# PSUM banks in order of release, squares summed over four chunks, and first chunks side by side in an eight-core decoder trunk

### Which function is being tuned?

```python
for l in range(2):
    h = rms_norm(x, mix_norm_g[l])
    a, gl, u_pool, g_conv, g_pool = split(h @ w_in[l])     # 512, 512, 512, 1024, 1024
    yc = causal_dwconv(a * sigmoid(gl), conv_dw_w[l]) + conv_dw_b[l]   # 31 taps
    yc = silu(layer_norm(yc)) @ w_conv_out[l]
    yp = grouped(multiscale_pool(u_pool), w_pool_grp[l]) * pool_scale[l]
    x = x + (sigmoid(g_conv) * yc + sigmoid(g_pool) * yp) @ w_out[l]
    hq = rms_norm(x, xattn_norm_g[l])                      # 4 heads, 256 memory tokens
    x = x + attention(hq @ w_q[l], mem_n @ w_kv[l]) @ w_o[l]
    hf = rms_norm(x, ffn_norm_g[l])
    gate, val = split(causal_dwconv(hf @ w_up[l], ffn_dw_w[l]))   # 2816 each, 3 taps
    x = x + (gelu(gate) * val) @ w_down[l]
return rms_norm(x, final_norm_g)                           # x: (16, 2048, 1024)
```

### What does the change do?

Banks come from a queue in order of release, and a bank held for a norm goes to the end of the queue when it is released. Squares are summed over four chunks instead of two before the sum matmul, so that a half has two of these instead of four. The norm's Ln and Exp follow in the same tick as the last sum (3 instead of 4), and two chunks are applied per tick everywhere (before: one, two or four). The first chunks of some halves are made by `lead_group`, with the contraction chunk as the outer loop, so that two to four banks are filled side by side and evicted one after the other. The mixer's first GLU of s = 0 is deferred by one tick, except in the first unit, and the key blocks of the memory count half as many ticks.

```diff
--- before.py
+++ after.py
@@ -431,6 +431,21 @@
             v_ = VEC.v(c, c + 1)
             return View(v_.ap.to_broadcast([128, 128]), v_.keys)
 
+        class Banks:
+            def __init__(self, items):
+                self.free = list(items)
+
+            def next(self):
+                b = self.free.pop(0)
+                self.free.append(b)
+                return b
+
+            def take(self):
+                return self.free.pop(0)
+
+            def release(self, b):
+                self.free.append(b)
+
         class Rot:
             def __init__(self, items):
                 self.items = items
@@ -460,7 +475,7 @@
             def release(self, item):
                 self.held.discard(self.items.index(item))
 
-        P = Rot(PS)
+        P = Banks(PS)
         GBR = Rot(GB)
         TWR = Rot(TW)
         TW0 = [Buf(GBt[:, 4 * T + i * 128 * NTAP:4 * T + (i + 1) * 128 * NTAP], "GB", 2, 8 * T + i * 256 * NTAP) for i in range(3)]
@@ -606,7 +621,18 @@
                 evac(s, pss[s])
             tick()
 
-        def proj_group(items, smajor):
+        def lead_group(items, s):
+            blks = [it[0](s) if callable(it[0]) else it[0] for it in items]
+            pss = [P.next() for _ in items]
+            nk = len(items[0][3])
+            for kc in range(nk):
+                for ps, b_, (_, ncol, col0, rhs, _) in zip(pss, blks, items):
+                    MM(ps.v(), b_.v(kc * ncol + col0, kc * ncol + col0 + 128), sub(rhs[kc], s), kc == 0, kc == nk - 1)
+            for ps, it in zip(pss, items):
+                it[4](s, ps)
+                tick()
+
+        def proj_group(items, smajor, lead=(0, 0)):
             reads_h = any(it[3] is H for it in items)
             if reads_h:
                 flush_tag((0,))
@@ -619,7 +645,9 @@
             for s in range(2):
                 if s == 1 and reads_h:
                     flush()
-                for blk, ncol, col0, rhs, evac in items:
+                if lead[s]:
+                    lead_group(items[:lead[s]], s)
+                for blk, ncol, col0, rhs, evac in items[lead[s]:]:
                     b_ = blk(s) if callable(blk) else blk
                     nk = len(rhs)
                     ps = P.next()
@@ -645,10 +673,10 @@
                     reads=o.keys, dma_sem="out%d_%d" % (c, s))
                 out_tokens.append(tok)
 
-        def residual_stage(items_wo_evac, kind, gbase, apply_rate=1):
+        def residual_stage(items_wo_evac, kind, gbase, lead):
             pn = [P.take(), P.take()]
             last = kind == "final"
-            lag_apply = (2, 4) if last else (0, 0)
+            lag_apply = (3, 5) if last else (0, 0)
             b, hf = now["b"], now["hf"]
 
             prev_sq = {}
@@ -658,20 +686,20 @@
                     TT("dve", sub(X[oc], s), ps.v(), sub(X[oc], s), ALU.add)
                     sq = SQR.next()
                     ACT(sq.v(), sub(X[oc], s), AF.Square)
-                    if oc % 2 == 0:
-                        prev_sq[s] = sq
-                    else:
+                    if oc % 4:
                         TT("dve", sq.v(), sq.v(), prev_sq[s].v(), ALU.add)
-                        defer(lambda: MM(pn[s].v(), ONESK.v(), sq.v(), oc == 1, oc == 7), 3, 2 if last else s)
+                    prev_sq[s] = sq
+                    tag = 2 if last else s
+                    if oc % 4 == 3:
+                        defer(lambda: MM(pn[s].v(), ONESK.v(), sq.v(), oc == 3, oc == 7), 3, tag)
                     if oc == 7:
-                        defer(lambda: norm_stats_fin(s, pn), 4, 2 if last else s)
-                        rate = max(apply_rate, 2) if s == 0 else apply_rate
+                        defer(lambda: norm_stats_fin(s, pn), 3, tag)
                         for c in range(8):
-                            defer(lambda c=c: norm_apply(s, c, kind, gbase, b, hf), 4 + lag_apply[s] + c // rate, 2 if last else s)
+                            defer(lambda c=c: norm_apply(s, c, kind, gbase, b, hf), 3 + lag_apply[s] + c // 2, tag)
                 return ev
 
             items = [(blk, ncol, col0, rhs, mk(oc)) for oc, (blk, ncol, col0, rhs) in enumerate(items_wo_evac)]
-            proj_group(items, True)
+            proj_group(items, True, (lead, 0))
 
         def mem_load(b):
             for i_ in range(2):
@@ -697,6 +725,7 @@
 
         def mixer(l, hf, first):
             LB = l * NVL
+            start = first and now["b"] == 0 and hf == 0
             flush_tag((0,))
             CP("pool", View(CVA.ap.rearrange("p (g n) -> p g n", g=NG)[:, :, 0:8], CVA.v().keys),
                View(CVH.ap[:, l * NG * 8:(l + 1) * NG * 8].rearrange("p (g n) -> p g n", g=NG), CVH.v(l * NG * 8, (l + 1) * NG * 8).keys))
@@ -721,6 +750,12 @@
 
             def ev_gl(c):
                 def ev(s, ps):
+                    if s == 0 and c == 0 and not start:
+                        defer(lambda: glu(s, ps), 1, 0)
+                    else:
+                        glu(s, ps)
+
+                def glu(s, ps):
                     ACT(sub(sgs[c], s), ps.v(), AF.Sigmoid)
                     o_ap = GLU[c].ap.rearrange("p (j n) -> p n j", j=4)[:, s * 128:(s + 1) * 128, :]
                     a_ap = psa[c].ap.rearrange("p (n j) -> p n j", j=4)
@@ -747,7 +782,7 @@
             for c in range(4):
                 items.append((b0, 512, c * 128, H, ev_a(c)))
                 items.append((b1, 512, c * 128, H, ev_gl(c)))
-            proj_group(items, True)
+            proj_group(items, True, (4 if start else 0, 4))
             off, ne = BTAB["wx"]
             S.add("pool", lambda h: h.dma_start(out=WX.ap, in_=wst[l, :, off:off + ne]), writes=WX.v().keys, dma_sem="wx")
             if first:
@@ -914,7 +949,7 @@
                         do_gate(k_next)
                         k_next += 1
             wob = [ring_get(l, "wo0"), ring_get(l, "wo1")]
-            residual_stage([(wob[oc // 4], 512, (oc % 4) * 128, MG) for oc in range(8)], "H", LB + 64)
+            residual_stage([(wob[oc // 4], 512, (oc % 4) * 128, MG) for oc in range(8)], "H", LB + 64, 3)
 
         def attn(l, hf):
             LB = l * NVL
@@ -929,7 +964,8 @@
                         for kc in range(8):
                             MM(ps.v(0, 256), blk.v(kc * 512 + cc * 128, kc * 512 + (cc + 1) * 128), MEMN[kc].v(), kc == 0, kc == 7)
                         ACT(KT[jb * 4 + cc].v(), ps.v(0, 256), AF.Copy)
-                        tick()
+                        if cc % 2:
+                            tick()
                 for jb in range(2):
                     blk = ring_get(l, "kv%d" % (2 + jb))
                     for mc in range(2):
@@ -940,7 +976,7 @@
                         tick()
             wqb = [ring_get(l, "wq0"), ring_get(l, "wq1")]
             proj_group([(wqb[qc // 4], 512, (qc % 4) * 128, H,
-                         (lambda s, ps, qc=qc: ACT(sub(Q[qc], s), ps.v(), AF.Identity, scale=1.0 / 16))) for qc in range(8)], True)
+                         (lambda s, ps, qc=qc: ACT(sub(Q[qc], s), ps.v(), AF.Identity, scale=1.0 / 16))) for qc in range(8)], True, (0, 4))
             ri = 0
             for hd in range(4):
                 for s in range(2):
@@ -965,7 +1001,7 @@
                             MM(pso.v(), VV[mc].v(hd * 256 + dc * 128, hd * 256 + (dc + 1) * 128), E[mc].v(), mc == 0, mc == 1)
                         TT("dve", sub(ATT[2 * hd + dc], s), pso.v(), rd.v(0, ST), ALU.mult)
             wab = [ring_get(l, "woa0"), ring_get(l, "woa1")]
-            residual_stage([(wab[oc // 4], 512, (oc % 4) * 128, ATT) for oc in range(8)], "H", LB + 72, apply_rate=4)
+            residual_stage([(wab[oc // 4], 512, (oc % 4) * 128, ATT) for oc in range(8)], "H", LB + 72, 3)
 
         def ffn(l, hf):
             LB = l * NVL
@@ -999,7 +1035,7 @@
                         res.append((fb, ub, fh, wb, is_gate))
                     cnt[0] += 1
                     posts.append((res, slot))
-                proj_group(items, smajor)
+                proj_group(items, smajor, (0, 4) if smajor and not split else (0, 0))
                 segs = [(0, ST), (ST, T)] if split else [(0, T)]
                 for res, slot in posts:
                     if hf == 0 and nhalf > 1:
@@ -1060,7 +1096,7 @@
                     ring_fill(n0 + p + NSLOT)
                 return d1[p]
 
-            residual_stage([((lambda s, oc=oc: d1_block(oc, s)), 256, oc % 2 * 128, rhs1) for oc in range(8)], kind, gbase)
+            residual_stage([((lambda s, oc=oc: d1_block(oc, s)), 256, oc % 2 * 128, rhs1) for oc in range(8)], kind, gbase, 2)
 
         def residual_add(oc):
             def ev(s, ps):
```

### Where does the old version spend its time?

The page is one execution under the profiler, slowest core; times in us unless marked ns, Lnnn a source line. Parts: engine busy times, 40 slices in busy tenths (PEclk is TensorE's granted clock), DMA queues, the critical chain, the costliest instruction groups (busy, mean ns, idle before and its releaser), DMA issues.

```text
span 4191.3 us, 56900 instructions; the slowest of 8 cores (4155.9 to 4191.3 us)
## 1 busy us (share of the span) xinstructions
PE 3937.4 (94%) x18320; PEld 1797.1 (43%) x18320; DVE 2655.0 (63%) x3240; ACT 1983.3 (47%) x3793; POOL 203.6 (5%) x379
## 2 busy tenths in 40 slices
PE   6999999999999999989999999999999989999898
PEld 2444444444443444434444444444444434444343
DVE  4537775377764876548775387653867549665576
ACT  3445435454454543445444464434645445453544
POOL 1000001000000000000010000100000000000000
PEclk9899999999999999999999999999999999999999
DMA  6552353534752336333574434534257524352242
GB/s 129 111 91 49 67 94 71 91 53 78 145 126 51 66 64 106 66 55 52 101 153 101 85 52 80 94 65 85 51 111 141 105 44 76 67 98 53 53 76 68
DMA packets 108816, 348.20 MB, mean 83 GB/s; under 512 B 11888, under 2 KB 46960, under 8 KB 83952
## 3 DMA queue, kind: packets, MB, share of 16 engines
q0 software_dynamic: 41760, 275.11, 38.3%
q1 hardware_dynamic: 66768, 69.46, 6.2%
HBM read 586.05 MB, written 16.78 MB: 144 GB/s over the span
## 4 chain that ended last, share of the span: by engine, by line
PE 85%; ACT 6%; DVE 4%; issue 3%; DMA 1%; SPq 0%; DVEq 0%; ACTq 0%; POOLq 0%; POOL 0%
PE ps L424 85%; ACT F L397 2%; DVE H L411 2%; ACT AR L397 1%; ACT L397 1%; ACT RS L397 1%; DVE AR L728 1%; ACT SQ L397 1%; DVE X L401 1%; DMA AR<-xT 0%; DVE SQ L401 0%; ACT GB L397 0%; DMA RING<-wst 0%; DVE X L411 0%; DMA AR<-AR 0%
## 5 line engine op out<-in xcount | busy, mean ns | idle before, releaser
L424 PE MATMUL ps<-H,RING 128*128 128x512 bf16 x10240 | 2321.9, 386 | 97.9 <-DVE H L411 47.7
L424 PEld LDWEIGHTS ps<-H,RING 128*128 128x128 bf16 x10240 | 1012.1, 99 | 1366.4 <-issue 249.0
L424 PE MATMUL ps<-AR,RING 128*128 128x512 bf16 x4864 | 1085.1, 380 | 34.1 <-ACT RS L397 21.6
L397 ACT ACTIVATE AR<-ps 128x512 bf16<-128x512 f32 (+1 forms) x1024 | 602.6, 600 | 675.6 <-PE ps L424 648.4
L411 DVE SCALAR_TENSOR_TENSOR F<-AR,VEC,F 128x1024 f32<-128x1024 bf16 (+1 forms) x576 | 687.9, 1194 | 100.9 <-ACT F L397 58.2
L424 PEld LDWEIGHTS ps<-AR,RING 128*128 128x128 bf16 x4864 | 475.1, 98 | 614.9 <-issue 60.6
L401 DVE TENSOR_TENSOR X<-ps,X 128x512 f32<-128x512 f32 x512 | 341.4, 686 | 280.4 <-PE ps L424 280.4
L397 ACT ACTIVATE SQ<-X 128x512 bf16<-128x512 f32 x384 | 241.9, 631 | 575.0 <-DVE X L401 493.0
L397 ACT ACTIVATE GB<-ps 128x512 bf16<-128x512 f32 x320 | 184.0, 606 | 467.0 <-PE ps L424 466.2
L500 POOL DMA_DIRECT2D RING<-wst x280 | 149.0, 532 | 3687.3 <-PE ps L424 3667.9
L397 ACT ACTIVATE GB<-F 128x1024 bf16<-128x1024 f32 x192 | 189.4, 987 | 279.3 <-DVE F L411 278.4
(11 more groups left out here) (75 smaller groups left out, 2049.5 us busy)
## 6 DMA issues: line engine op xcount, KB each, us to landing
RING<-wst POOLq DMA_DIRECT2D x184, 1024.0 KB, 10.1
RING<-wst POOLq DMA_DIRECT2D x64, 704.0 KB, 8.4
RING<-wst POOLq DMA_DIRECT2D x32, 768.0 KB, 7.6
AR<-AR SPq DMA_DIRECT2D x256, 64.0 KB, 4.6
X<-xT SPq DMA_DIRECT2D x64, 256.0 KB, 14.2
yT<-X SPq DMA_DIRECT2D x64, 256.0 KB, 8.4
AR<-xT SPq DMA_DIRECT2D x40, 256.0 KB, 7.0
WX<-wst POOLq DMA_DIRECT2D x8, 1280.0 KB, 15.7
```

The costliest lines, as they stand in the source:

```text
L397: S.add("act", lambda h: h.activation(out=out.ap, in_=in_.ap, func=func, scale=s, **kw), reads=rd, writes=out.keys)
L424: S.add("pe", lambda h: h.matmul(out.ap, lhsT=lhsT.ap, rhs=rhs.ap, start=start, stop=stop), reads=lhsT.keys + rhs.keys, writes=out.keys)
```

### How fast was the old version?

| | before |
|---|---|
| time, median of 3 runs | 4167.49 us (4167.48 to 4446.34) |
| profiled execution's own time | 4192.85 us |
| span of its slowest core (core 3) | 4191.3 us |
| spans of the eight cores | 4155.9 to 4191.3 us |
| mean granted TensorE clock, core 3 | 0.978 |
| TensorE busy | 3937.4 us, 94% of the span, 18320 matmuls |
| VectorE busy | 2655.0 us, 63% |
| ScalarE busy | 1983.3 us, 47% |
| chain that ended last | TensorE 85%, ScalarE 6%, VectorE 4%, issue 3% |

### What happened to the run time?

New time over old: 0.9884, so faster.

The changed kernel takes 4120.17 us (median of 4 runs, lowest 4116.1) against 4167.48 us: 0.9884 of the time before, with a 95% interval of 0.9861 to 0.9906. It is faster, by about 47 us instead of the predicted 95. Apart from these two medians, all times are of runs in which both halves of the chip ran at a like clock (three of the four here, 4116.1 to 4124.1 us; in the fourth one half was granted 0.92 and the run took 4323.3 us).

The account below looks back on a forecast made before the run. TensorE, busy 94% of the span, was taken as the bound. Terms of 35 + 18 + 10 + 25 + 15 = 103 us were cut to 95 for reappearing bank waits, giving 4072 us, range 4025 to 4130 us.

Parts of the forecast that it names:

- 8 us that the prediction had set aside: On TensorE: some saved time reappears as waits for banks after bursts of evictions, so 95 us is taken instead of 103.
- 35 of the 47.7 us of waits for H would come back: Mostly at the feed-forward's head: four banks side by side need H only every 0.9 us, norm starts earlier; 35 us back.
- A bank released by a norm goes to the end of the line: 18 us: At banks read by a norm's Ln and Exp: the next matmul no longer lands on one; 18 of 24.7 us back.
- The deferred GLU lets the norm go first on ScalarE: 10 us: At TensorE's waits for the gate's sigmoid: the norm's work goes first on ScalarE; 10 of 22.0 us back.
- Half the sum matmuls: 25 us: On TensorE: summing four chunks halves the 192 sum matmuls; 36 us at mean time, 22 pipelined, 25 taken.
- 15 of the 50.4 us of waits for the sums: At the sums of squares: half as many waits, but 96 more VectorE additions, 41 us in all; only 15 us back.
- The slower side, 4214 us: all additions and all bursts show: On TensorE: 41 us of additions and 66 us of residual adds all show, only 60 us come back; 4214 us.

### Why was the prediction right in direction and range, and wrong by half in size?

The change saved about 47 us, 4167.5 to 4120.2 us, because it took away TensorE's waits for the normalized input H (47.7 to 4.8 us), for the bank that the norm still read (24.7 us to nothing) and for the gated product of the feed-forward (13.2 to 0.6 us), together with 96 matmuls that sum squares. It did not save twice as much mainly because in the same move the wait for the sums of squares, already the largest, grew from 50.4 to 85.0 us, and because 31 us of other waits came up, against 8 us that the prediction had set aside for such. The larger part of the wait for the sums comes from VectorE's idle time behind ScalarE: with the same additions issued one chunk later VectorE's idle time before them fell from 249.7 to 63.4 us, TensorE's wait from 85.0 to 40.5 us, and the kernel took 4052 us. The forecast held the time in its range of 4025 to 4130 us, but gave 0.60 to a gain of over 2% and 0.35 to one within 2%, which is what came (1.2%).

Point by point:

- *35 of the 47.7 us of waits for H would come back.* 42.9 us did. The place was half wrong: it was said to be mostly the head of the feed-forward stage, but in the trace of before about half, 24 us, lay at the head of the mixer. Nor were the side-by-side chunks the whole reason: without them 24.6 us of the wait were back, so that some 20 us are theirs. The rest goes with other parts of the change: with H applied a tick later 11 us were back, and the others were not tried alone. And the kernel without them took 4115 to 4125 us, as fast as with them: what they take from these waits returns as waits for the sums, for banks behind a burst of four evictions (F, 13.5 us) and for the copies of the GLU's result into phases. A saved wait was counted as saved time, which it was not.
- *A bank released by a norm goes to the end of the line: 18 us.* Right. All 24.7 us went; with the old rotation put back the wait was 18.5 us and the time 4141 to 4144 us, 23 us longer.
- *The deferred GLU lets the norm go first on ScalarE: 10 us.* Wrong: 22.0 us before and 25.3 us after, eight times, some 3 us each, as ever. These waits were never at the GLU: each lies some 80 us or more into a mixer, at the sigmoid of a gate, which stands on ScalarE behind 8 us of activations for the convolution's norm.
- *Half the sum matmuls: 25 us.* About right as a term: neighbours in the trace follow each other in 0.22 us, so 96 of them are 21 us. On cores of equal clock TensorE's busy time fell by 35 us in all.
- *15 of the 50.4 us of waits for the sums.* This is the step that failed. The wait rose by 34.6 us, a miss of 50 us and the largest of all. It is as much as the 48 us between the predicted 4072 and the measured 4120 us, but that is in part chance: the other misses nearly cancel (H, the banks and the gated product gave 27 us more than was counted on and TensorE's busy time 10 us more; the sigmoid gave 10 us less, and 31 us of other waits came up against the 8 us set aside). The prediction priced the 96 new additions at their busy time, 0.43 us each or 41 us, and that is what they cost VectorE in work (81.7 to 122.5 us). But each addition reads a square that ScalarE makes only after the residual add just before it, and VectorE, which takes its queue in order, stands idle about 0.9 us for it. A chunk with an addition costs VectorE 1.92 us where TensorE needs 1.77; six of eight chunks have one now, four had before. In the second half of a product, where the norm's applications to H are in the same queue, VectorE becomes what the stage waits for: 68 of the 85.0 us are waited there. With pairs put back in the changed kernel the wait was 62.1 us and the time 4096 to 4100 us: the four-chunk sum, though it removes 96 matmuls, cost about 20 us more than it saved. The side-by-side groups made most of the rest of the rise: without them the wait was 74.7 us, and nothing of it lay at the first sum of a first half, where the change has 17 us.
- *The slower side, 4214 us: all additions and all bursts show.* It named the right resource, VectorE in the last product of each stage, but by its busy time, and did not see the idle time behind ScalarE.

What the rows ahead of the change had told: the pair additions already had 160.1 us of idle time before them for 192 additions, 0.83 us each, with ScalarE's squares as the releaser. That is twice the additions' own 0.43 us, and it was there to be multiplied.

The rival reading, that the norm's earlier application stands in the way, does not hold as the main cause of the wait: applied a tick later, the wait for the sums was still 76.2 us and had mostly moved to the last sum of the second half. But the earlier application had a price that the prediction, which counted it as a gain, did not see: applied a tick later the kernel took 4108 us, and the spans of its cores had a mean of 4095 us instead of 4110 us, with more idle time of TensorE (246.0 instead of 237.7 us) but a clock of 0.992 instead of 0.986.

A long wait has a second price that no term of the sum held. A wait of 4.30 us at one sum was followed by 5 us at a granted clock of 0.66, with 12 matmuls in them, against 24 in the 5 us after that, while three waits of 1.73, 0.55 and 1.45 us in the same stage before had left the clock at 1.00. Where the long waits were made shorter, by pairs or without additions, the mean granted clock of the slowest core was 0.990 and 0.991 instead of 0.986. It does not explain why the change gave 47 us and not 95, for over the whole run the clock was 0.985 before (core 5): behind the waits for H that went, the low clock had stood as well (0.50 over 4 us in one place of before). The Trainium skill, "TensorE: Matmul & The Clock Gate", section "Part 1: The HAM clock gate", has a gate that halves the clock after little use; the trace agrees, 0.66 behind the wait of 4.30 us. How much of the 68 us of the late additions is the clock and how much the wait was not separated; the profile has 41.2 us less idle time and 16.1 us less busy time for the same matmuls, at 0.988 on its slowest core against 0.986.

### What carries over to other kernels?

Price an added instruction on an in-order queue by its busy time plus the idle time that its kind already has before it, and multiply both: an operand that another engine has only just been asked for costs a round trip, here twice the instruction. Issuing such an instruction one chunk later, so that its operand is old, adds no work and here was worth 68 us, more than the whole change. And when several small waits are merged into a long one, look at the granted clock behind it, since the sum of the waits is then not the whole price. A wait is best placed in the order of time before a term is built on it: here one sigmoid's wait was taken for another's, 80 us away.

### What did the runs show that was not expected?

- A TensorE that had stood idle 4.30 us ran the next 5 us at a granted clock of 0.66; with the late additions a wait of 2.96 us at the same place was still followed by 0.66 over 5 us. Three shorter waits in one stage were followed by 1.00.
- Leaving out 288 additions, 122.5 us of VectorE's busy time, took about 99 us off a kernel in which VectorE was busy 65% of the span and TensorE 94%.
- The side-by-side groups removed some 30 us of waits and changed the time by nothing measurable.
- Applying H one tick later made TensorE's idle time 8 us longer and the kernel some 12 to 15 us faster, at a mean clock of 0.992 instead of 0.986.
